# Modulation blocks of shift and scale together, segments by pairs, and expert transfers of 1 MB

**Profile.** One profiled execution on the slowest core, in us unless ns is written; L12 is line 12 of the kernel. 1 busy time (PEld: TensorE's weight loads), 2 busy tenths in 40 slices (PEclk: granted clock), 3 DMA queues, 4 the chain that ended last, 5 costly groups with the idle time before them and its releaser, 6 DMA issues.

```text
span 1778.5 us, 18819 instructions
## 1 busy us (share of the span) xinstructions
PE 1697.8 (95%) x7152; PEld 800.8 (45%) x7152; DVE 648.1 (36%) x1375; ACT 289.9 (16%) x735; POOL 118.6 (7%) x161
## 2 busy tenths in 40 slices
PE   7999999999999998898999999999999998988988
PEld 3466566654434332242345565666553432323322
DVE  1257555566122120121124566565661211201211
ACT  2234222012101010000022432221030100000100
POOL 0251000000000000000012500000000000000000
PEclk9999999999999999999999999999999999999999
DMA  9531233765999999999983223238559999999997
GB/s 396 186 116 48 107 119 119 279 236 198 411 429 428 428 428 429 428 428 428 426 348 139 101 82 115 105 116 330 224 212 413 428 428 429 429 428 428 429 428 327
DMA packets 49250, 533.81 MB, mean 300 GB/s; under 512 B 5856, under 2 KB 7040, under 8 KB 10528
## 3 DMA queue, kind: packets, MB, share of 16 engines
q1 hardware_dynamic: 45360, 522.74, 71.3%
q0 software_dynamic: 2112, 7.97, 1.3%
q10 hardware_dynamic: 1712, 2.20, 0.4%
HBM read 530.76 MB, written 2.13 MB: 300 GB/s over the span
## 4 chain that ended last, share of the span: by engine, by line
PE 74%; DMA 22%; DVE 2%; issue 1%; ACT 1%; SPq 0%; POOL 0%; DVEq 0%
PE bank L2081 21%; DMA ring<-in_w_moe 21%; PE bank L1682 12%; PE bank L1701 7%; PE bank L1748 6%; PE bank L2118 5%; PE bank L1930 5%; PE bank L1784 2%; DMA ring<-in_w_mix 2%; PE bank L1844 2%; PE bank L1997 1%; PE bank L1710 1%; PE bank L1819 1%; PE bank L1673 1%; PE bank L1670 1%; PE bank L1868 1%
## 5 line engine op out<-in xcount | busy, mean ns | idle before, releaser
L1682 PE MATMUL bank<-hT,ring 128*128 128x384 f32 x768 | 258.2, 489 | 0.0
L2081 PE MATMUL bank<-M,hT 128*64 128x512 f32 x992 | 221.4, 595 | 16.6 <-DMA M<-in_w_moe 16.1
L2081 PE MATMUL bank<-ring,hT 128*64 128x512 f32 x1024 | 227.1, 594 | 9.9 <-DMA ring<-in_w_moe 9.9
L1682 PEld LDWEIGHTS bank<-hT,ring 128*128 128x128 f32 x768 | 143.6, 190 | 102.5 <-issue 6.7
L2081 PEld LDWEIGHTS bank<-ring,hT 128*64 128x64 f32 x1024 | 72.5, 137 | 156.0 <-issue 139.8
L2081 PEld LDWEIGHTS bank<-M,hT 128*64 128x64 f32 x992 | 69.9, 137 | 158.1 <-issue 133.9
L1701 PE MATMUL bank<-M,ring 128*128 128x384 f32 x384 | 136.1, 498 | 0.7 <-ACT M L792 0.7
L2081 PE MATMUL bank<-ring,M 128*64 128x512 f32 x512 | 115.4, 596 | 15.5 <-DMA ring<-in_w_moe 14.2
L2081 PE MATMUL bank<-M 128*64 128x512 f32 x512 | 115.9, 595 | 14.4 <-DMA M<-in_w_moe 14.4
L1748 PE MATMUL bank<-ring,hT 128*128 128x512 f32 (+1 forms) x288 | 117.6, 568 | 0.5 <-DVE hT L1113 0.3
L989 ACT ACTIVATE hT<-bank 128x512 f32<-128x512 f32 x32 | 19.1, 598 | 571.9 <-PE bank L2081 571.9
(11 more groups left out here) (243 smaller groups left out, 1537.8 us busy)
## 6 DMA issues: line engine op xcount, KB each, us to landing
ring<-in_w_moe SPq DMA_DIRECT2D x96, 2048.0 KB, 30.7
M<-in_w_moe SPq DMA_DIRECT2D x94, 2048.0 KB, 30.4
ring<-in_w_mix SPq DMA_DIRECT2D x110, 1024.0 KB, 5.2
arena<-in_w_moe SPq DMA_DIRECT2D x2, 2048.0 KB, 14.7
ring<-in_w_mix SPq DMA_DIRECT2D x4, 576.0 KB, 5.0
arena<-in_bias_rows POOLq DMA_DIRECT2D x4, 512.0 KB, 6.5
g2slot<-in_bias_rows POOLq DMA_DIRECT2D x4, 512.0 KB, 7.3
M<-in_counts POOLq DMA_DIRECT2D x2, 768.0 KB, 8.1
```

Source lines behind the costliest of these rows:

```text
L1682: ins = mm(ps[:, 0:TOK], w[:, q, (j % 4) * P:(j % 4 + 1) * P], hT[:, 4 * h + q, :], start=(h == 0 and q == 0), stop=(h == 1 and q == 3))
L2081: ins = mm(bank[b][64 * e:64 * e + 64, :], lhs(e, 4 * h + q), w[:, q, :], start=(h == 0 and q == 0), stop=(h == 1 and q == 3))
```

**Old kernel.**

- time, median of three runs: 1780.69 us
- profiled execution: its own time, its span: 1780.58 us, 1778.5 us
- TensorE busy: 1697.8 us, 95% of the span
- VectorE, ScalarE, GpSimd busy: 648.1, 289.9, 118.6 us
- HBM read: 530.76 MB, 300 GB/s over the span
- granted TensorE clock, mean: 0.998 of full speed
- chain that ended last, by engine: TensorE 74%, DMA 22%, VectorE 2%, issue 1%, ScalarE 1%

**Task.**

```python
def block(x, mod, lp, ctx=None):
    sh1, sc1, g1, sh2, sc2, g2 = jnp.split(mod, N_MOD, axis=-1)       # six parts of 1024
    h = rmsnorm(x, lp['norm1_g']) * (1 + sc1) + sh1
    y, new = token_mixing(h, lp, ctx)                                 # starts with z = h @ w_in
    x = x + g1 * y
    h = rmsnorm(x, lp['norm2_g']) * (1 + sc2) + sh2
    x = x + g2 * ec_moe(h, lp['w_router'], lp['w_gate'], lp['w_up'], lp['w_down'])
    return x, new

def ec_moe(h, w_router, w_gate, w_up, w_down):                        # 16 experts, all 1024 wide
    aff = jax.nn.softmax(jnp.einsum('bnd,de->ben', h, w_router).astype(jnp.float32), axis=1)
    vals, idx = lax.top_k(aff, cap)                                   # cap = 2 n / 16 tokens an expert
    xg = jax.vmap(lambda hb, ib: hb[ib])(h, idx)
    a = jnp.einsum('becd,edf->becf', xg, w_gate)
    u = jnp.einsum('becd,edf->becf', xg, w_up)
    o = jnp.einsum('becf,efd->becd', jax.nn.silu(a) * u, w_down) * vals[..., None]
    ...

# mod = silu(c) @ w_mod[l] + b_mod[l], once for the context tokens (c_ctx) and once for the latent ones (c)
```

**Modification.** Modulation blocks 0 to 3 are laid out anew in HBM: block q now holds 256 columns of the shift and the 256 columns of the scale that belong to the same two channel blocks. The front of each layer goes by four pairs of channel blocks: modulation block q, its columns, two transposes, two evacuations, and then a quarter of the contraction of segment 0, while the last quarter of segment 1 is computed in between. All modulation rows are copied by ScalarE. The order of the units and of their issue follows. In the expert phase each transfer of 2 MB becomes two of 1 MB (8 KB in each partition), each with a quarter of the contraction for both experts, a landing semaphore of its own, and a slot released on its own.

```diff
@@ plan_banks
-    for k, i in enumerate((0, 2)):
-        use(("mod", i), k)
-    use(("modcol", 0), 2)
-    for kb in (FRONT + BACK if l else BACK + FRONT):
-        use(("h1", kb), 4 + kb % 4)
-    for s in range(2):
-        for t in range(T):
-            use(("seg", s, t), 3 * s + t)
-    for k, i in enumerate((1, 3)):
-        use(("mod", i), 6 + k)
-    use(("modcol", 2), 6)
+    use(("mod", 0), 0)
+    use(("modcol", 0), 3)
+    for q in range(NQ):
+        if q:
+            use(("mod", q), 6)
+            use(("modcol", q), 7)
+        for k in range(2):
+            use(("h1", 2 * q + k), 6 + k)
+        if q == 0:
+            for j in range(2):
+                for t in range(T):
+                    use(("seg", j, t), 3 * j + t)
@@ sync engine
             def load_double(l, gr, j):
 
-                s = DOUBLES[j % ND]
-                both = more_ring[:, s - RING:s - RING + 2, :] if s >= RING else ring[:, s:s + 2, :]
-                sp.dma_start(both, a["w_moe"][l, 2 * gr + j // 12, j % 12].rearrange("p (e n) -> p e n", e=2))\
-                    .then_inc(landed[s], 16)
+                for h in range(2):
+                    load_half(l, gr, j, h)
+            def load_half(l, gr, j, h):
+
+                s = DOUBLES[j % ND]
+                sp.dma_start(expert_half(s, h), a["w_moe"][l, 2 * gr + j // 12, j % 12, :, h * UNIT:(h + 1) * UNIT])\
+                    .then_inc(landed[s + h], 16)
...
-                    if j >= ND:
-                        wait_pair(l, gr, (j - ND) // 12, (j - ND) % 12)
-                    elif not first:
-                        wait_pair(l, gr - 1, 1, j + 12 - ND)
+                    if j >= ND or not first:
+                        before = (gr, (j - ND) // 12, (j - ND) % 12) if j >= ND else (gr - 1, 1, j + 12 - ND)
+                        wait_front(l, *before)
+                        load_half(l, gr, j, 0)
+                        wait_pair(l, *before)
+                        load_half(l, gr, j, 1)
+                        continue
@@ vector engine
-            def mod_row(l, i):
-                ps = wait_full(dve, l, ("mod", i))
-                read(l, ("mod", i), V.tensor_copy(row_of(i), ps[:, :]))
...
+            def h_evac(l, q):
+                kb = 2 * q
                 ps = wait_full(dve, l, ("h1", kb))
+                V.tensor_scalar(hT[:, kb, 0:P], ps[:, 0:P], amp[0][:, kb, 0:1], shift[0][:, kb, 0:1], ALU.mult, ALU.add)\
+                    .then_inc(front_dve, 1)
+                dve.wait_ge(front_dve, NQ * l + q + 1)
+                read(l, ("h1", kb), V.tensor_scalar(hT[:, kb, P:TOK], ps[:, P:TOK], amp[0][:, kb, 1:2], shift[0][:, kb, 1:2],
+                                                    ALU.mult, ALU.add))
...
+                for q in range(NQ):
+                    mod_cols(l, 0, q, 2 * q, 2 * q + 2, q + 1)
+                    h_evac(l, q)
@@ tensor engine
                 if l == 0:
                     mod(l, 0)
-                    norm_turn(l, "h1", 0, BACK)
-                mod(l, 2)
-                begin(l, ("modcol", 0))
-                mod_cols(l, 0, 0, 0, False)
-                mod_cols(l, 0, 2, 1, True)
-                norm_turn(l, "h1", 0, FRONT)
+                    norm_turn(l, 0)
+                    mod_cols(l, 0)
+                else:
+                    mod_cols(l, 0)
+                    norm_turn(l, 0)
                 segment(0, 0, range(T))
-                if l > 0:
-                    norm_turn(l, "h1", 0, BACK)
-                mod(l, 1)
-                mod(l, 3)
-                segment(1, 0, (0,))
-                begin(l, ("modcol", 2))
-                mod_cols(l, 2, 1, 0, False)
-                mod_cols(l, 2, 3, 1, True)
-                segment(1, 0, (1, 2))
-                segment(0, 1, range(T))
-                segment(1, 1, range(T))
-                for h in range(2):
-                    segment(2, h, range(T))
+                for q in range(1, NQ):
+                    mod(l, q)
+                    segment(1, q - 1, (0, 1))
+                    mod_cols(l, q)
+                    norm_turn(l, q)
+                    segment(1, q - 1, (2,))
+                    segment(0, q, range(T))
+                segment(1, NQ - 1, range(T))
+                for q in range(NQ):
+                    segment(2, q, range(T))
@@ tensor engine, expert phase, project()
-                        for q in range(4):
-                            for e in range(2):
-                                ...
+                        for f in range(2):
+                            if resident:
+                                pe.wait_ge(resident_in, 16 * (l + 1))
+                                at = arena[:, f * UNIT:(f + 1) * UNIT]
+                            else:
+                                pe.wait_ge(landed[s + f], 16 * (l * LANDS[s + f] + LANDED[s + f] + gr * (24 // ND) + j // ND + 1))
+                                at = expert_half(s, f)
+                            w = at.rearrange("p (e q n) -> p e q n", e=2, n=512)
+                            for q in range(2):
+                                for e in range(2):
+                                    ins = mm(bank[b][64 * e:64 * e + 64, :], lhs(e, 4 * h + 2 * f + q), w[:, e, q, :],
+                                             start=(h == 0 and f == 0 and q == 0), stop=(h == 1 and f == 1 and q == 1))
+                            if f == 0:
+                                ins.then_inc(front_used, 1)
@@ host: order of the weights
         w = v["w_mod"][:, half, i * 512:(i + 1) * 512]
+            if i < NQ:
+                w = np.concatenate([v["w_mod"][:, half, c + i * 256:c + (i + 1) * 256] for c in (0, D)], axis=2)
...
-    return out
+    out = out.reshape(L, NP, 12, P, 2, 2, 1024).transpose(0, 1, 2, 3, 5, 4, 6)
+    return out.reshape(L, NP, 12, P, 2 * UNIT)
```

More of the change, by code:

```diff
@@ L104, in count_table @@
     return out.reshape(1, 4 * TOK)
-FRONT, BACK = tuple(range(KB // 2)), tuple(range(KB // 2, KB))
-MODROW = {0: 0, 2: 1, 1: 0, 3: 1}
+NQ = KB // 2
 TILES = (1, 2, 0)
@@ L209, in plan_units @@
     units = []
-    units += [("mod", 1, 1), ("mod", 0, 0), ("mod", 0, 1), ("mod", 2, 0), ("mod", 2, 1), ("seg", 0, 0), ("mod", 1, 0),
-              ("mod", 3, 0), ("seg", 1, 1), ("mod", 3, 1), ("seg", 1, 0), ("seg", 0, 1)]
+    units += [("mod", 2, 1), ("mod", 0, 0), ("mod", 0, 1), ("mod", 1, 0), ("mod", 1, 1), ("seg", 0, 0), ("mod", 2, 0),
+              ("seg", 1, 0), ("seg", 1, 1), ("seg", 0, 1), ("mod", 3, 0), ("mod", 3, 1)]
     for s in (2, 3):
@@ L227 @@
 NU = len(UNITS)
-ISSUE = [1, 2, 3, 4, 5, 6, 0, 7, 9, 10, 11, 8] + list(range(12, NU - 4)) + [NU - 1, NU - 2, NU - 4, NU - 3]
+ISSUE = [1, 2, 5, 3, 4, 7, 6, 0, 9, 10, 11, 8] + list(range(12, NU - 4)) + [NU - 1, NU - 2, NU - 4, NU - 3]
 UNIT_AT = {u: n for n, u in enumerate(UNITS)}
@@ L238 @@
 LANDED = [sum(slot_of(u) == s for u in UNITS) for s in range(RINGX)]
-LANDS = [c + (12 * NP // ND - (s == DOUBLES[16 % ND]) if s % 2 == 0 else 0) for s, c in enumerate(LANDED)]
+LANDS = [c + 12 * NP // ND - (s // 2 * 2 == DOUBLES[16 % ND]) for s, c in enumerate(LANDED)]
 SUMMED = (6, 7, 8, 9, 4, 5, 10, 11)
@@ L392, in hybrid_step @@
         first_half_used = sem("first_half_used")
+        front_used = sem("front_used")
         x_in = sem("x_in")
@@ L416, in hybrid_step @@
         cols_ready = sem("cols_ready")
-        back_ready = sem("back_ready")
         sq_ready = sem("sq_ready")
@@ L502, in unit_width, with expert_half @@
             return {"wq": 3 * QR}.get(u[0], UNIT)
-        def expert_slot(s):
-            at = ring[:, s, :] if s < RING else more_ring[:, s - RING, :]
-            return at.rearrange("p (k n) -> p k n", n=512)
+        def expert_half(s, h):
+            return ring[:, s + h, :] if s < RING else more_ring[:, s + h - RING, :]
         def row_of(i):
-            return modrow[:, MODROW[i], :]
+            return modrow[:, i % 2, :]
         def part_sum(i, s):
@@ L547, in wait_mixing, with wait_front @@
                     wait_full(sp, l, last_group(u))
+            def load_half(l, gr, j, h):
+                s = DOUBLES[j % ND]
+                sp.dma_start(expert_half(s, h), a["w_moe"][l, 2 * gr + j // 12, j % 12, :, h * UNIT:(h + 1) * UNIT])\
+                    .then_inc(landed[s + h], 16)
             def load_double(l, gr, j):
-                s = DOUBLES[j % ND]
-                both = more_ring[:, s - RING:s - RING + 2, :] if s >= RING else ring[:, s:s + 2, :]
-                sp.dma_start(both, a["w_moe"][l, 2 * gr + j // 12, j % 12].rearrange("p (e n) -> p e n", e=2))\
-                    .then_inc(landed[s], 16)
+                for h in range(2):
+                    load_half(l, gr, j, h)
+            def wait_front(l, gr, c, j):
+                sp.wait_ge(front_used, 12 * (l * NP + 2 * gr + c) + j + 1)
             def load_early(l):
@@ L645, in _ @@
                 if l == 0:
-                    pool.wait_ge(landed[slot_of(UNITS[5])], 16)
```

(107 more changed lines are left out.)

**Effect.** Run time went up by 1.0%.

The kernel with the change takes 1799.12 us, the median of four runs (1798.99 to 1799.34), against 1781.54 us before (four runs, 1779.1 to 1782.75). The ratio is 1.0102, with a 95% interval of 1.0088 to 1.0116: slower, by some 18 us. The profiled execution took 1798.99 us and spans 1796.9 us, 18.4 us more than the span before.

What follows compares the result with a forecast made beforehand. DMA engines were taken to set the pace in both expert phases. 1780.7 + 16 (slower pieces) - 3.6 - 2 (halves) + 3.5 (fronts) = 1794.6 us; likeliest 1793 us, range 1779 to 1799, slower at 0.75.

Steps and rivals of the forecast that it cites:

- pieces of 8 KB move more slowly: Expert phases: transfers at 420 instead of 428 GB/s lengthen about 415 us of DMA-bound work per layer by 8 us: +16 us.
- Halves give some of it back: Expert phases: TensorE can start after 1 MB and slots are released earlier: -3.6 us and -2 us.
- an earlier last wait: End of each layer's expert phase: the last wait ends 1.8 us earlier, half a transfer's matmuls: -3.6 us.
- an earlier refill: Expert phases: a slot is released 1.8 us earlier when the queue first refills, partly saturated already: -2 us.
- The front: Each layer ahead of its experts: +1.5 us in layer two and +2 us in layer one, +3.5 us together.
- 3.7 us of moved work: Layer two's front: modulation block 2, both blocks' columns and four transposes now come after the segments have begun: some 3.7 us.
- a start 2.5 us sooner: Layer two's front: segments start perhaps 2.5 us sooner, as VectorE skips a modulation-row copy and scales two columns, not four.
- 0.4 us in each of three later pairs: Front: TensorE waits about 0.4 us for VectorE per later pair, the second transpose reusing the modulation columns' bank.
- the 2 us of layer one: Layer one's front: estimated to take 2 us longer, part of the +3.5 us.
- The way to no loss: Expert phases: halves still move at 428 GB/s, 420 belonging to start-up; ends at 1778.6 us; faster overall had chance 0.13.

**Why the prediction was right about the direction and wrong about the size.**

The kernel became 18 us slower for two reasons of about the same size: the expert weights moved in pieces of 8 KB instead of 16 KB (422 instead of 428 GB/s), and the new front of each layer cost about 10 us in all, of which the largest part that could be named is TensorE's clock falling to half. The forecast was 12 us. It had the first reason, put at more than it cost, and missed most of the second; the errors partly cancel.

**The expert phases are bound by DMA, and pieces of 8 KB move more slowly: right in kind, too large in size.** The step took 420 GB/s, read from a stretch where only 8 KB weights move, for the new rate, and +16 us for both layers. The rate became 422 GB/s. With only the contiguous piece changed from 16 to 8 KB, in unchanged 2 MB transfers, the two expert phases grew by 6.1 and 6.4 us, 12.4 us together, and the kernel took 1792.6 us against 1780.5 us. The term was 3.6 us too large: the rate fell by 1.4%, not 1.9%, and the 420 GB/s came from a window of 10 us, which in the kernel after reads 423 GB/s. This is one of the two main causes of the measured loss. Per transfer of 2 MB the rates give 4.90 and 4.97 us; 0.07 us more on 16 engines for 128 more pieces is about 9 ns of a DMA engine for each piece, an estimate from these numbers.

**Halves give some of it back: right in kind, too large in size.** The step counted 5.6 us for both layers, an earlier last wait and an earlier refill. Against whole transfers of 8 KB pieces, with the old front in both, the halved ones saved 2.4 and 1.9 us, 4.2 us in all. Expert phases together: +10.4 us forecast, +8.5 us measured.

**The front was put at +3.5 us and cost 9.7 us: this step failed.** With the new front alone and the old transfers the kernel took 1792.65 us against 1780.49 us, so the front is the other main cause, as large as the first. Part of the miss is arithmetic: for layer two the forecast named 3.7 us of moved work, a start 2.5 us sooner, and 0.4 us in each of three later pairs, which make 2.4 us and not the 1.5 us that were put down; the 2 us of layer one had no working at all. (The 3.7 us themselves hold with half of the 2.02 us of columns and six transposes, not with all the columns and four.) Most of the chain of waits was read rightly. The segments of layer two started 2.2 us sooner after the end of the experts in that kernel (10.7 instead of 12.9 us; forecast 2.5), against 3.7 us of work moved behind their start. Each later pair waits 0.35 us for VectorE (forecast 0.4). What the sum left out is TensorE's clock. The work that used to fill the wait for the normalised rows was gone, TensorE stood still for 1.85, 0.16, 0.51 and 0.46 us in layer two, and the granted clock fell to 0.81 and then 0.50 (1.2 GHz) ahead of the first quarter of segment 0, the first columns of `w_in`. Its twelve matmul instructions then took 7.46 us in layer one and 7.24 us in layer two. With the gaps filled by idle work they took 5.39 us in both, at a granted clock of 1.00 in layer two. That is 2.1 and 1.9 us, and 0.8 us more on the modulation columns of layer one: 4.7 us, the largest part of what the term lacked. This is shown on the timeline and not in the kernel's time: with the gaps filled the kernel took 1798.33 us, which can't be told from 1799.12 us.

The old order met the half clock in layer two too:

```profile
900.00:903.00 3.00, 2.97 (x15) 2.60 (x14) 1.12 (x6) 0.40 (x2) 0.13 (x1) 0.50 1.03 421
```

But it met it while it was doing its twelve transposes; the 24 instructions of its first half took 10.72 us, hardly more than the 10.54 us of layer one. That was in part luck of the one trace: in the two kernels that kept the old front and changed only the expert weights they took 11.28 and 11.51 us.

Two more pieces are known. The whole transposes of a later pair take 1.26 us from first to last, where half of the twelve of before took 0.76 us: 0.5 us for each of six pairs, of which the forecast had counted 0.4. And a modulation unit of layer two arrived 1.11 us late; with the halved transfers alone that wait was there too (1.14 us), with the new front alone it was not. So it belongs to the halves, and the sum had put their effect on the next layer's front at nothing: with the halved transfers alone, layer two's stretch ahead of its experts grew by 3.0 us.

By the end of the segments of layer one the loss was already 5.9 us (92.09 against 86.16 us), more than the 4.4 us at the first expert matmul. The profiled execution of before had lost 1.6 us in the attention that the one of after did not lose. The table by stretch of the kernel before shows a granted clock of 0.97 over 152 to 200 us:

```profile
152.00:200.00 48.00, 47.17 (x203) 28.25 (x203) 34.41 (x90) 16.11 (x52) 0.00 (x0) 0.97 0.31 110
```

The same stretch of the kernel after has 1.00:

```profile
152.00:200.00 48.00, 47.38 (x214) 28.23 (x213) 32.83 (x82) 18.41 (x57) 0.00 (x0) 1.00 0.24 88
```

This 1.6 us isn't an effect of the change: the same part of the attention shows the clock dip in some traces and not in others, whichever front they have. From the end of the segments to the first expert matmul, layer one took 365.3 us before, 365.4 us with the new front alone and 365.1 us with the halves alone, but 363.8 us in the kernel after, 363.7 us with only the pieces changed and 363.7 us with the gaps filled; in layer two it was 363.6 us in four of the six traces and 365.4 and 365.3 us with the new front alone and with the gaps filled. With it set aside, the two fronts cost 5.9 and 5.3 us, 7.7 us more than the 3.5 us forecast. The clock explains 4.7 us of that, the transposes of the later pairs 0.6 us, the late modulation unit 1.1 us; of the other 1.3 us, 0.9 us are the arithmetic named above, and the rest was not taken apart. The Trainium skill, "TensorE: Matmul & The Clock Gate", section "What's actually happening", says that the default state is throttled, that activity releases it, and that the point of change isn't tied to the start of the kernel. The dip that comes and goes between traces (0.97 before, 1.00 after) fits that.

**The range.** The likeliest time was 1793 us, with a top of 1799 us. The measured 1799.12 us lies just outside, and the front's term is what put it there: with 9.7 instead of 3.5 us for it, and 8.5 instead of 10.4 us in the experts, the sum is 1781.5 + 9.7 + 8.5 = 1799.7 us. That it missed by so little is luck, since the expert terms erred the other way. The way to no loss that was named, that expert halves move at 428 GB/s all the same, didn't happen.

**What to carry to other kernels.**

Where DMA engines are saturated, splitting transfers for an earlier start buys about half of one transfer's work, once in each such phase, while smaller contiguous pieces cost their share on every byte: here 1.4% of the rate, 12.4 us over both layers, against 4.2 us given back. Order the weights in HBM so that the piece stays long, or don't split.

Independent work that stands in TensorE's queue ahead of a wait isn't only filler to be moved: it may also hold the clock. When such work is moved behind the wait, count the wait, the moved work, and the next few microseconds of matmuls at half pace. Putting idle work there brings the pace back, as seen here, but this study could not show it in the kernel's time.

**What the runs showed that was not expected.**

- In layer one of the kernel after the table by stretch reads a granted clock of 1.00 from 18 to 24 us, while the weight loads of that stretch take 0.34 us instead of 0.19 and start 0.85 us apart instead of 0.43. The pace of the instructions shows the half clock where the column does not.
- The attention stretch, the same code in all these kernels, costs 1.5 to 1.7 us more in some traces, by a dip of the clock in a stretch whose longest wait of TensorE is 0.67 us (46.5 against 45.0 us).
- TensorE's busy share was 95% before and after, and its busy time grew by 18.0 us with the same 7152 matmuls, about as much as the span did. Yet with only the pieces made smaller the span grew by 11.6 us and the busy time by 2.0 us, and with the halved transfers alone by 11.5 and 15.4 us: busy time follows how the matmuls are grouped, and the clock, and doesn't measure the loss.
